# A hybrid encoder layer on 8 cores: row loads and row stores issued by SyncE's queue, with the weights, instead of by GpSimd's

### What is the reference?

```python
h = x
h = h + 0.5 * swiglu(rms_norm(h, ffn1_norm), w_gate1, w_up1, w_down1)   # D_FF 2816
u = rms_norm(h, mix_norm) @ w_in            # 1024 -> [q 512 | k 128 | v 128 | pool 512]
a = window_attention(rope(q), rope(k), v, sink)     # 8 heads of 64, 2 kv heads, +-128 tokens
p = multiscale_pool(pool)                            # windows 2, 4, 8, 16
h = h + concat([a, p]) @ w_out
h = h + 0.5 * swiglu(rms_norm(h, ffn2_norm), w_gate2, w_up2, w_down2)
out = rms_norm(h, final_norm)
```

### What does the change do?

The branches of three kinds of step, `load_xs`, `load_h` from tile 5 on and `store`, and the wait for the last stores, are taken out of `pool_program` and put into `sync_program`. Their waits, slots and sizes stay as they are, and so does `STEPS`. TensorE's, VectorE's and ScalarE's instructions are the same, in the same order.

```diff
--- before.py
+++ after.py
@@ -781,23 +781,6 @@
                     e.wait_ge(eased, nth(*s))
                     e.tensor_tensor(out=RS[:, use, t:t + 1], in0=SS[:, use, t:t + 1], in1=POWER[:],
                                     op=ALU.pow).then_inc(rooted, 1)
-                elif kind == "load_xs":
-                    t = s[1]
-                    k = xs_tiles.index(t)
-                    if k >= 2:
-                        e.wait_ge(normed, nth("xn", xs_tiles[k - 2], 0))
-                    e.dma_start(out=XS[:, k % 2, :], in_=x_d[t * 128:(t + 1) * 128, :]).then_inc(xs_in[k % 2], 16)
-                elif kind == "load_h" and s[1] >= 5:
-                    t = s[1]
-                    if t >= HS:
-                        e.wait_ge(out_stored[t % HS], 16 * (t // HS))
-                    e.dma_start(out=H[:, t % HS, :], in_=x_d[t * 128:(t + 1) * 128, :]).then_inc(h_in[t % HS], 16)
-                elif kind == "store":
-                    t = s[1]
-                    e.wait_ge(final_done, nth("final", t))
-                    e.dma_start(out=out_d[t * 128:(t + 1) * 128, :], in_=H[:, t % HS, :]).then_inc(out_stored[t % HS], 16)
-            for slot in range(HS):
-                e.wait_ge(out_stored[slot], 16 * len(range(slot, NT, HS)))
 
         def sync_program(e):
 
@@ -843,10 +826,27 @@
                         if n == 8:
                             e.wait_ge(wd_recast, 64)
                         e.dma_start(out=WD[:, 0:len(chunks), :], in_=kept).then_inc(wd_in, 16)
+                elif kind == "load_xs":
+                    t = s[1]
+                    k = xs_tiles.index(t)
+                    if k >= 2:
+                        e.wait_ge(normed, nth("xn", xs_tiles[k - 2], 0))
+                    e.dma_start(out=XS[:, k % 2, :], in_=x_d[t * 128:(t + 1) * 128, :]).then_inc(xs_in[k % 2], 16)
+                elif kind == "load_h" and s[1] >= 5:
+                    t = s[1]
+                    if t >= HS:
+                        e.wait_ge(out_stored[t % HS], 16 * (t // HS))
+                    e.dma_start(out=H[:, t % HS, :], in_=x_d[t * 128:(t + 1) * 128, :]).then_inc(h_in[t % HS], 16)
+                elif kind == "store":
+                    t = s[1]
+                    e.wait_ge(final_done, nth("final", t))
+                    e.dma_start(out=out_d[t * 128:(t + 1) * 128, :], in_=H[:, t % HS, :]).then_inc(out_stored[t % HS], 16)
                 elif kind == "load_const" and s[1] == 3:
                     e.dma_start(out=COS[:], in_=cos_d).then_inc(tables_in, 16)
                     e.dma_start(out=SIN[:], in_=sin_d).then_inc(tables_in, 16)
                     e.dma_start(out=GFIN[:], in_=gfin_d).then_inc(tables_in, 16)
+            for slot in range(HS):
+                e.wait_ge(out_stored[slot], 16 * len(range(slot, NT, HS)))
 
         block = E(nc.Block())
```

### Where does the old version spend its time?

One profiled execution on the slowest core, in us unless ns is written; L12 is line 12 of the kernel. 1 busy time (PEld: TensorE's weight loads), 2 busy tenths in 40 slices (PEclk: granted clock), 3 DMA queues, 4 the chain that ended last, 5 costly groups with the idle time before them and its releaser, 6 DMA issues.

```text
span 2619.3 us, 39272 instructions; the slowest of 8 cores (2587.4 to 2619.3 us)
## 1 busy us (share of the span) xinstructions
PE 2337.9 (89%) x12708; PEld 1133.9 (43%) x12708; DVE 1380.9 (53%) x2381; ACT 805.9 (31%) x1541; POOL 185.5 (7%) x401
## 2 busy tenths in 40 slices
PE   4668688797999979999899979999899988999995
PEld 3434243343444434444444434444344434544442
DVE  2324355355664557544665546655575446657543
ACT  2111234112442234312443124422343124434311
POOL 2100000001000010000100010000100000000100
PEclk8878799998999989999999989999899999999998
DMA  9988879644325432354324443254423543333442
GB/s 196 199 175 187 145 139 129 186 154 165 105 89 177 152 138 93 117 163 167 129 93 148 151 165 103 92 170 152 145 96 116 165 156 129 113 105 115 135 152 81
DMA packets 120052, 366.03 MB, mean 140 GB/s; under 512 B 9584, under 2 KB 10096, under 8 KB 119280
## 3 DMA queue, kind: packets, MB, share of 16 engines
q1 hardware_dynamic: 98352, 280.28, 33.1%
q0 software_dynamic: 21504, 83.24, 16.0%
HBM read 369.64 MB, written 51.38 MB: 161 GB/s over the span
## 4 chain that ended last, share of the span: by engine, by line
PE 73%; DMA 14%; DVE 4%; issue 4%; POOL 2%; ACT 2%; another core or an unknown queue 0%; SPq 0%; DVEq 0%; POOLq 0%; ACTq 0%
PE ps L430 40%; PE ps L442 19%; PE ps L465 5%; PE ps L551 4%; DMA out<-H 3%; DMA wgu2b<-wgu 3%; DMA WGU<-wgu 3%; DMA WGU<-wgu1b 2%; PE ps L499 2%; PE ps L453 1%; DMA H<-x 1%; DMA wgu1b<-WGU 1%; DVE H L731 1%; POOL RS L782 1%; PE ps L487 1%
## 5 line engine op out<-in xcount | busy, mean ns | idle before, releaser
L430 PE MATMUL ps<-XNT,WGU 128*128 128x512 bf16 (+2 forms) x5984 | 1314.6, 376 | 82.8 <-DMA WGU<-wgu1b 42.1
L430 PEld LDWEIGHTS ps<-XNT,WGU 128*128 128x128 bf16 x5984 | 585.5, 100 | 713.8 <-issue 154.4
L442 PE MATMUL ps<-WD,HID 128*128 128x512 bf16 x2816 | 650.4, 381 | 1.2 <-DVE HID L648 1.2
L565 ACT ACTIVATE TH<-ps 128x512 f32<-128x512 f32 (+1 forms) x374 | 213.1, 570 | 1077.0 <-PE ps L430 1076.8
L643 DVE SCALAR_TENSOR_TENSOR SG<-TH,ps 128x512 bf16<-128x512 f32 (+1 forms) x374 | 244.7, 654 | 527.1 <-ACT TH L565 526.0
L660 DVE SCALAR_TENSOR_TENSOR H<-ps,H 128x512 f32<-128x512 f32 x512 | 349.7, 689 | 207.3 <-PE ps L442 207.0
L442 PEld LDWEIGHTS ps<-WD,HID 128*128 128x128 bf16 x2816 | 267.0, 98 | 317.3 <-issue 23.5
L648 DVE TENSOR_TENSOR HID<-ps,SG 128x512 bf16<-128x512 f32 (+1 forms) x374 | 247.0, 660 | 179.6 <-PE ps L430 162.3
L610 ACT ACTIVATE P<-SC,NM 128x385 bf16<-128x385 f32 (+1 forms) x256 | 154.1, 604 | 207.1 <-DVE NM L705 206.4
L465 PE MATMUL ps<-WIN,XNTB 128*128 128x288 bf16 (+2 forms) x768 | 153.6, 344 | 15.4 <-DVE XNTB L665 15.4
L779 POOL TENSOR_SCALAR SS<-SS 128x1 f32<-128x1 f32 x128 | 29.9, 234 | 1920.4 <-ACT JUNK L572 1918.2
(11 more groups left out here) (56 smaller groups left out, 964.3 us busy)
## 6 DMA issues: line engine op xcount, KB each, us to landing
WGU<-wgu2b SPq DMA_DIRECT2D x176, 512.0 KB, 3.6
WGU<-wgu1b SPq DMA_DIRECT2D x154, 512.0 KB, 3.5
WD<-wd2b SPq DMA_DIRECT2D x16, 1536.0 KB, 7.5
WD<-wd1b SPq DMA_DIRECT2D x14, 1536.0 KB, 8.6
WD<-wd2b SPq DMA_DIRECT2D x16, 1280.0 KB, 6.5
WD<-wd1b SPq DMA_DIRECT2D x14, 1280.0 KB, 6.8
out<-H POOLq DMA_DIRECT2D x32, 512.0 KB, 3.3
H<-x POOLq DMA_DIRECT2D x27, 512.0 KB, 4.6
```

Of the source, the lines that this page charges most:

```text
L430: i = e.matmul(out=PS[bank(*s)][:, 0:nn], lhsT=w[:, 0 if kind == "gate" else 1, k, :], rhs=XNT[ps % 2][:, k, o:o + nn], start=(k == 0), st ...
L442: i = e.matmul(out=PS[bank(*s)][:], lhsT=HID[:, hid_slot(ps, c), li * 128:(li + 1) * 128], rhs=WD[:, ci, nh * 512:(nh + 1) * 512], start=( ...
L565: e.activation(out=TH[:, k % 2, 0:nn], in_=PS[bank(*s)][:, 0:nn], func=AF.Tanh, scale=0.5).then_inc(tanh_done, 1)
```

### What were the times without the change?

| | |
|---|---|
| median of the runs | 2617.3 us (lowest 2616.7) |
| the profiled execution's own time | 2620.8 us |
| its span on the slowest core, core 6 | 2619.3 us (the other cores 2587.4 to 2617.0) |
| mean granted TensorE clock, core 6 | 0.953 of full speed |
| TensorE matmul busy | 2337.9 us, 89% of the span |
| VectorE busy | 1380.9 us, 53% |
| ScalarE busy | 805.9 us, 31% |
| GpSimd busy | 185.5 us, 7% |
| DMA moved | 366 MB, of it 280 MB by SyncE's (hardware) queue and 83 MB by GpSimd's (software) queue |
| DMAs of rows issued by GpSimd | 32 stores, 27 loads into H, 23 loads into XS, 512 KB each |

### What happened to the run time?

New time over old: 0.967, so faster.

The changed kernel takes 2530.4 us (median of four executions, 2528.8 to 2531.6) against 2616.7 us of the kernel before beside it: a ratio of 0.967 (95% interval 0.9651 to 0.9689), 86.2 us less. The profiled execution has a time of 2530.5 us and a span of 2528.9 us on core 6, where before it was 2620.8 and 2619.3 us. Executions in which one die ran at a lower clock are left out of all medians and ratios from here on.

The account below looks back on a forecast made before the run. GpSimd's instruction order was taken to put loads into H in series with the tails' computation, idling TensorE. 2620.8 - 82 + 5 = 2543.8, forecast as 2540 us since the profiled execution lay above the median; range 2512 to 2580.

Parts of the forecast that it names:

- term 1: Six second-layer pass ends (tails): with loads into H and stores off GpSimd, roots no longer wait behind them; 82 us less.
- a tile takes 4.40 us: VectorE in a tail: 3.20 us from completing addition to `final`, 1.20 to the next addition, so `final`s 4.40 us apart.
- the prediction's own signs of being wrong: In the tails: gaps ending with a WGU load, `final`s 7 us or more apart, clock down; or start over 10 us late.
- only issue time is saved: Rival for the tails: VectorE's chain spaces the `final`s, so only GpSimd's issues go, 28 us in six; 2594 us, chance 0.07.
- the nearest row: TensorE in a tail: the 2.63 us gap before 1263.03, followed by full-pace matmuls, taken as model for the 2.8 us gap.
- the working's own total for the idle time: TensorE's three gaps in the third tail shrink to about 2.8, 1.2 and 0.3 us, taking 8.7 us of idle time away.
- term 2: SP's queue in the tails: chunk 5's weights land 6 to 9 us after issue, hidden with 3 to 6 us to spare.
- term 3: The 23 loads into XS: their wait was over each time and they go two passes ahead; nothing.
- term 4: First pass: four loads into H stand behind write-backs on SP's queue; 5 us cost, bounds 0 and 25.5.
- the cover of the 16.4 us: At the start, 16.4 of tile 5's 25.5 us delay fall within an existing wait for weights; 9 are not covered.
- transfers set the pace: At the start, later waits are mostly transfers, whose number does not change, so part of the uncovered 9 us is made up.
- term 5: Program end: the wait for the last stores moves to SP; the last store ends the chain on either queue; nothing.

Follow-up runs that it names:

- e4: The kernel before with each load into H placed later, behind the tail's roots and stores, every DMA on its old queue: 2539.8 us, ratio 0.9704.
- e5: The changed kernel with `final`, store and load into H each two units later in the order: 2496.2 us, ratio 0.954.
- e6: The changed kernel with each load into H directly behind its store on SyncE, ahead of chunk 5's weights: 2574.9 us, ratio 0.9838.
- e10: The changed kernel itself, measured again on one chip beside variants of its start: 2531.2 us, ratio 0.9676.
- e11: The changed kernel with tiles 5 to 8 loaded by GpSimd as in the kernel before, a second measurement: 2530.5 us, ratio 0.9674.
- e9: The changed kernel with tiles 5 to 8 loaded directly behind tiles 0 to 4 at the head of SyncE's queue: 2527.5 us, ratio 0.9664.
- e8: The kernel before with only the last four stores and their wait moved to SyncE: 2610.1 us, ratio 0.9978.
- e3: The changed kernel with tiles 5 to 8 loaded by GpSimd as in the kernel before, first measurement: 2538.6 us, ratio 0.9689.

### Why the forecast came out 10 us too high

The forecast was 2540 us and the time is 2530.4. The mechanism held; several of its steps were off, in part against each other: the start and the end made it too high by 5 and 9.8 us, the sixth tail too low by 7. That the sum came within 10 us is in part luck.

**The tails' order (term 1) held in five tails and was mis-sized in the sixth.** The step "a tile takes 4.40 us" came out at 4.39 to 4.40, and e4 shows, with every DMA on its old queue, that GpSimd's order alone does it. By the prediction each of the first five tails gives 85/6 = 14.2 us, 71 in all; measured are 70.4 (477.2 - 406.8, table). The sixth was left at some 11 us, and gives 4.1. There GpSimd's order is not what spaces the later `final`s (6.9 and 7.4 us apart, and 7 us or more was one of the prediction's own signs of being wrong). In that pass (384 columns per matmul, not 512) ScalarE has a pair of score exponentials (L610) ahead of the tile's square, and they wait for VectorE's minimum, which stands behind the `final` before: `final`, two masks, minimum, two exponentials, square, root, `final`. Gaps of 5.83 and 4.97 us are left, and with them the low clock: 0.50, the level of 1.2 GHz, from 2079.5 to 2084.5. e5, which puts `final` two places later, brings the three distances to 4.4, 5.8 and 4.4 us, and this tail gains most by it, 7.8 us. The 4.1 us lie near the price of the rival "only issue time is saved" (four stores and four loads, 4.6 us per tail), whose condition, that VectorE's chain spaces the `final`s, holds here for the last two distances; but the third has not changed at all, and the first two gained 2.7 and 2.8 us. The term is 74.5 and not 82.

**The clock did not stay up after 2.8 us.** The prediction chose, by the nearest row, that it would. The gap came out at 2.80 and the clock in the 3.8 us behind it is 0.61, a mixture of its two levels; 1.00 follows. That costs some 1.5 us (seven matmuls at 0.45 instead of 0.24, 1.89/8). It did not show in the sum because the second gap vanished altogether where 1.2 us had been left, and the working's own total for the idle time was loose (5.50 + 4.63 + 2.63 less 4.3 is 8.5, the text has 8.7; measured 9.4).

**SP's queue (term 2) was hidden, but with less to spare.** Six to nine microseconds to landing were forecast, and 8.7 came. The start was later: the weights were expected to go out at about 1245 with 12 us to go, and went out with 10.0 to go (1209.81 to 1219.84), as the third load ahead of them waits 5.0 us for its store and not 3.6. With the landing at the upper end of its range, spare time is 1.3 us, not 3 to 6. e6 shows what the other side of that costs.

**XS (term 3) costs no time, though it does wait now.** ScalarE waits 27.4 us, eight times, for XS rows that never were late before; on that queue they stand behind other waits. The tails (81.4 against 81.3 in e4, where XS stays on GpSimd), the stretches between them (210.0 us in before, after and e4) and the last passes (364.2 against 365.1 in e4) show nothing of it.

**The start (term 4) shows no cost, where 5 us were put.** Its places were right (flip at 77.2 for 79.9, chunk 5 at about 91 for 94), as was the cover of the 16.4 us. The remaining 9 us fell to 4.1 by a converting load of WD (113.0 against 108.9) and to 0.5 by the first WD load without conversion (266.0 against 265.5): this fits the prediction's guess that transfers set the pace, which no run tests by itself. The medians of e10, e11 and e9 (2531.2, 2530.5 and 2527.5) have intervals of 4 us to either side, so a cost of a few us is not excluded.

**The end (term 5) was wrong.** "The last store is the end of the chain on either queue": it is not. Behind it the program waited 9.7 us for GpSimd's DRAIN, which no timeline shows, and the change takes 9.8 us away. The term was put at nothing because the profile's chain of work ends with that store, issued at 2605.86; the DRAIN is not part of the chain. Even in the changed kernel the DRAIN is the last to end, by 0.5 us. The distance of 13.4 us between the last store's issue and the span's end was there to be read before.

So -82, +5 and 0 became -74.5, 0 and -9.8, in sum -84.3 instead of -77. The other 1.9 us of 86.2 lie within what the start scatters by: with the same program up to there, the fifth WD load goes out at 487.4 (before), 480.9 (e4) and 479.5 (e8).

The Trainium skill's rule in "DMA: Bandwidth & Descriptors" (section "Issuing engines are not separate DMA queues"), that issuers share the same DMA engines and a choice among them saves only issue time, agrees with e4 in the tails: with all DMAs on their old issuers they are as short as in the changed kernel. What the change of issuer won there was the order of one engine's instructions. At the end of the program the measurement goes beyond the rule: the issuer also decided how long GpSimd's DRAIN takes and when it starts, 9.8 us that are no issue time.

### What carries over to other kernels?

When a DMA waits for a semaphore on an engine that also computes, look first at what stands behind it in that engine's order: here one number in the table of places gave the same 75 us as the move to another queue. Before calling a queue free, work out when the last waiting transfer ahead of the next needed weights will land, not only how long the weights take. And compare the end of the span with the last store's issue: what stands between them is time, too, even where no engine is counted as busy.

### What was not expected of the hardware?

GpSimd's DRAIN at the program's end takes longer the more DMAs that engine has issued: 5.43 us after 58, 8.78 after 108, 9.70 after 140 (the table above). The part of it that lies beside other work costs nothing (all but 0.5 us in the changed kernel), and all of its length counts when GpSimd issues the last store and waits for it. Whether the count of DMAs is the cause, or something that goes with it, no run here separates.

The wait for converted weights at the start is elastic: when x came 24 us earlier (e3 and e11, the same kernel), or for all nine tiles at once (e9), TensorE's wait moved from x to the weights, and SyncE's fifth WD load came at 479.1 (e11) and 479.4 us (e9), against 482.4 in the changed kernel beside them.
